# Query latent weights loaded in quarters behind the third tile, squares one block earlier, some key and query copies on ScalarE

**Profile.** How to read it: one execution, slowest core, us unless ns; L and a number is a source line. 1 busy time by engine, 2 the same in 40 slices (tenths; PEclk the granted TensorE clock), 3 DMA queues, 4 the chain that set the end, 5 groups by cost and what they waited for, 6 DMA issues and landing times.

```text
span 3219.3 us, 61465 instructions; the slowest of 8 cores (3212.6 to 3219.3 us)
## 1 busy us (share of the span) xinstructions
PE 3116.9 (97%) x25001; PEld 1929.2 (60%) x25408; DVE 1162.3 (36%) x2230; ACT 1028.9 (32%) x1227; POOL 153.3 (5%) x292
## 2 busy tenths in 40 slices
PE   5999999999999999999999999999999999999998
PEld 3555577777777777777785545444444444444444
DVE  5444454444444444444442003316133111111114
ACT  3565444444444444444452112111110000000012
POOL 1000000000000000000001110000000000000010
PEclk8999999999999999999999999999999999999999
DMA  9645300000000000000046785255443444444485
GB/s 161 100 86 99 70 8 15 15 15 15 15 15 8 8 8 8 8 8 8 2 104 107 134 148 98 46 86 95 76 79 66 79 76 75 79 73 78 79 165 169
DMA packets 49811, 208.08 MB, mean 65 GB/s; under 512 B 5888, under 2 KB 6016, under 8 KB 46336
## 3 DMA queue, kind: packets, MB, share of 16 engines
q0 software_dynamic: 41472, 174.15, 31.6%
q1 hardware_dynamic: 8064, 29.99, 2.9%
HBM read 369.85 MB, written 8.39 MB: 117 GB/s over the span
## 4 chain that ended last, share of the span: by engine, by line
PE 90%; DVE 4%; issue 3%; ACT 2%; DMA 2%; POOL 0%; DVEq 0%; SPq 0%; ACTq 0%; POOLq 0%
PE ps L312 24%; PE ps L1368 10%; PE ps L830 8%; PE ps L788 7%; PE ps L794 7%; PE ps L764 7%; PE ps L744 7%; PE ps L1245 3%; PE ps L517 3%; PE ps L1420 3%; PE ps L1152 2%; PE ps L715 1%; DMA AR<-xaT 1%; PE ps L1125 1%; PE ps L1049 1%
## 5 line engine op out<-in xcount | busy, mean ns | idle before, releaser
L806 ACT ACTIVATE AR<-ps 128x768 bf16<-128x768 f32 (+1 forms) x656 | 603.0, 919 | 669.2 <-PE ps L794 596.3
L312 PE MATMUL ps<-AR 128*128 128x512 bf16 x3502 | 780.7, 379 | 4.7 <-issue 0.4
L312 PEld LDWEIGHTS ps<-AR 128*128 128x128 bf16 x3584 | 350.4, 98 | 418.8 <-issue 2.2
L830 PE MATMUL ps<-AR 128*128 128x129 bf16 x4608 | 373.4, 221 | 7.9 <-DVE AR L769 5.2
L788 PE MATMUL ps<-AR 128*128 128x256 bf16 (+2 forms) x2176 | 358.7, 279 | 1.8 <-DVE AR L730 0.9
L794 PE MATMUL ps<-AR 128*128 128x256 bf16 (+2 forms) x2176 | 358.5, 279 | 0.0
L830 PEld LDWEIGHTS ps<-AR 128*128 128x128 bf16 x4608 | 303.7, 98 | 73.4 <-issue 10.3
L1368 PE MATMUL ps<-AR 128*128 128x512 bf16 x1506 | 340.0, 381 | 1.7 <-issue 0.2
L764 PE MATMUL ps<-AR 128*128 128x128 bf16 x4096 | 290.2, 220 | 4.4 <-DVE AR L585 3.7
L764 PEld LDWEIGHTS ps<-AR 128*128 128x128 bf16 x4096 | 260.0, 98 | 56.7 <-issue 6.7
L517 PE MATMUL ps<-AR 128*128 128x512 bf16 x964 | 262.4, 397 | 19.1 <-DVE AR L439 13.5
(11 more groups left out here) (155 smaller groups left out, 2291.7 us busy)
## 6 DMA issues: line engine op xcount, KB each, us to landing
AR<-wts POOLq DMA_DIRECT2D x256, 512.0 KB, 5.1
AR<-xaT POOLq DMA_DIRECT2D x14, 2048.0 KB, 16.1
AR<-xoT SPq DMA_DIRECT2D x16, 512.0 KB, 4.6
AR<-xo SPq DMA_DIRECT2D x8, 1024.0 KB, 9.3
y<-AR SPq DMA_DIRECT2D x16, 512.0 KB, 4.8
AR<-xaT POOLq DMA_DIRECT2D x8, 512.0 KB, 31.6
AR<-rows SPq DMA_DIRECT2D x12, 256.0 KB, 6.2
AR<-wcA POOLq DMA_DIRECT2D x4, 576.0 KB, 18.0
```

What stands on the lines that cost most here:

```text
L312: ins = h.matmul(ps[:, out_pair_b + half, :], w3[:, k, :], act3(k)[:, half * 512:(half + 1) * 512], start=(k == 0), stop=(k == 15))
L806: sc.add("act", lambda h: h.activation(out=pT[pt][:, :, 0:w], in_=ps[:, sb:sb + 2, 0:w], func=AF.Exp), reads=pregs(sb), writes=(("pT", pt),))
L830: ins = h.matmul(ps[:, ob, o:o + 129], pT[pt][:, r, i * n + (j - s["jl"]) * 128:i * n + (j - s["jl"] + 1) * 128], vaug[:, kb, :], start=(k ...
```

**Timings so far.**

- time, median: 3221.74 us
- profiled execution, its own time: 3221.04 us
- its span, slowest core: 3219.3 us
- TensorE (PE) busy: 3116.9 us (97%)
- VectorE (DVE) busy: 1162.3 us (36%)
- ScalarE (ACT) busy: 1028.9 us (32%)
- chain that ended last: PE 90%, DVE 4%, issue 3%, ACT 2%, DMA 2%

**Task.**

```python
proj = h @ w_in                       # u, v, z_a, c_q, c_kv, k_rope, z_b, q_m, z_m
...
q  = (rmsnorm(c_q,  q_norm_g)  @ w_uq ).reshape(B, S, 16, 192)   # 128 nope + 64 rope
kv = (rmsnorm(c_kv, kv_norm_g) @ w_ukv).reshape(B, S, 16, 256)   # 128 key + 128 value
k_pe = apply_rope(k_rope, cos, sin)   # shared by all heads
s = einsum('bhqd,bhkd->bhqk', q, k) * 192 ** -0.5                # causal
o = softmax(s) @ v
```

**Change tried.** The load of `wcQ` moves from ahead of tile 0 to behind tile 0 and the load of `xa` for tile 2; it is issued in four parts with regions of their own. Its scaling moves from behind tile 1 into tile 2, right before its first use (behind the copy of block 3). From tile 2 on, the square of quarter q is issued with block q-1, not q. The query copy (all heads) and the key copies of tiles 0 to 5 go from VectorE to ScalarE. No line of the diff touches the rotary scores.

```diff
-    place("wcQ", 98, 16)
+    for q in range(4):
+        place(("wcQ", q), 98 + 4 * q, 4)
...
     load_xa(1, 4)
-    sc.dma("pool", lambda h, sem: h.dma_start(out=wcq[:, :, :], in_=wcQ_d[:, :, :]).then_inc(sem, 16), "wcQ", 1, writes=("wcQ",))
...
-            sc.add("pe", mm, reads=(("xa", xb_, q), "wcQ" if is_q else ("wcA", q)), writes=pregs(bank, 1) + (() if is_q else pregs(kr, 1)))
+            sc.add("pe", mm, reads=(("xa", xb_, q), ("wcQ" if is_q else "wcA", q)), writes=pregs(bank, 1) + (() if is_q else pregs(kr, 1)))
...
             for b in range(4):
-                if b > 0:
-                    sc.add("act", lambda h, b=b: h.activation(out=sq[:, 4 * b:4 * b + 4, :], in_=xt[:, 4 * b:4 * b + 4, :], func=AF.Square),
-                           reads=(("xa", xb_, b),), writes=(("sq", b),))
+                for q in ((1,), (2,), (3,), ())[b]:
+                    sc.add("act", lambda h, q=q: h.activation(out=sq[:, 4 * q:4 * q + 4, :], in_=xt[:, 4 * q:4 * q + 4, :], func=AF.Square),
+                           reads=(("xa", xb_, q),), writes=(("sq", q),))
                 accs = [(b, 0)] + ([(4, 1)] if own and b == (3 if u == NQ_ else 0) else [])
                 for slot, is_q in accs:
+                    if is_q and u == NQ_:
+                        for q in range(4):
+                            scale_w(range(4 * q, 4 * q + 4), wcq, ("wcQ", q))
...
-                        sc.add("dve", lambda h: h.tensor_scalar(out=qn[hd % 2][:, hs], in0=ps[:, b, :], scalar1=QSC, scalar2=None, op0=ALU.mult),
+                        sc.add("act", lambda h: h.activation(out=qn[hd % 2][:, hs], in_=ps[:, b, :], func=AF.Copy, scale=QSC),
...
-                sc.add("dve", lambda h: h.tensor_copy(out=kT[:, t * 512:(t + 1) * 512], in_=ps[:, b, :]), reads=pregs(b, 1), writes=(("kT", t),))
+                if t < 6:
+                    sc.add("act", lambda h: h.activation(out=kT[:, t * 512:(t + 1) * 512], in_=ps[:, b, :], func=AF.Copy), reads=pregs(b, 1), writes=(("kT", t),))
+                else:
+                    sc.add("dve", lambda h: h.tensor_copy(out=kT[:, t * 512:(t + 1) * 512], in_=ps[:, b, :]), reads=pregs(b, 1), writes=(("kT", t),))
...
-        if u == 1:
-            scale_w(range(16), wcq, "wcQ")
+        if u == 0:
+            for q in range(4):
+                sc.dma("pool", lambda h, sem, q=q: h.dma_start(out=wcq[:, 4 * q:4 * q + 4, :], in_=wcQ_d[:, 4 * q:4 * q + 4, :]).then_inc(sem, 16),
+                       "wcQ%d" % q, 1, writes=(("wcQ", q),))
```

**Effect.** The kernel now needs 0.85% less time.

| | before | after |
|---|---|---|
| time, median, runs beside each other | 3223.2 us | 3198.32 us |
| profiled execution, its own time | 3221.04 us | 3197.91 us |
| its span, slowest core | 3219.3 us | 3196.3 us |
| ratio after to before | | 0.9915, 95% interval 0.9888 to 0.9942 |

The kernel is faster by 0.85% by the ratio, which counts one execution of the kernel before that took 3238.5 us (its other four took 3221.0 to 3224.5 us), and by 23 us (0.7%) by the profiled executions. 3198 us lies inside the forecast range, near its lower end, but the forecast gain was 14 us.

What follows compares the result with a forecast made beforehand. The prediction took loads to set the pace at the start and TensorE in attention. From 3221.7 us it took 9 for the start and 4 for the squares, zero for attention: about 3208 us, range 3197 to 3223.

Steps and rivals of the forecast that it cites:

- The start: Before tile 2: query weights moved behind x let it start near 62 us, 13 us earlier; scaling costs 5; net 9 us.
- The saving of 1 or 2 us of low clock behind the shorter stop: Start of tile 2: the shorter TensorE stop may also spare 1 or 2 us of low clock after it.
- The squares: Squares issued one block sooner remove most of the 4.6 and 2.8 us that TensorE waits for them: 4 us.
- Attention: 128 copies, about 0.67 us each, go from VectorE to ScalarE, under half busy: zero, give or take a few us.
- The strongest way to the other side: Attention: copies between ScalarE's exponentials delay scores; if half cost TensorE 0.67 us, 43 us, giving 3251 us; no own chance.
- late weights help the later tiles: Tiles after tile 2, rival from the experiments, not the prediction: later weights bring every x earlier; 20 us or more; no chance given.

**Why the forecast had the right direction and half the size.**

The measured gain of 23 us (3221.04 to 3197.91 us in the profiled executions; ratio 0.9915) comes for the most part from two stalls of TensorE in the first 400 us. Its larger part, 13 us, comes from issuing the squares one block sooner: ScalarE squares a tile's x for the norm, TensorE stood still until it could sum these squares, and behind about half of these stops it then ran at half clock. With that part alone the kernel before went to 3208.6 us (ratio 0.9959, 0.9942 to 0.9977).

- **The start: right.** The forecast said that the third tile (tile 2) waits for its x because the query weights stand ahead of it in the load queue, that tile 2 would start near 62 us, and that 9 us net would be left. It started at 61.83 us on core 4, where it had started at 73.14. The scaling of the query weights, now ahead of the query matmuls inside tile 2, gave part of it back: from the last latent matmul of the tile to the end of the query matmuls it took 8.3 us, where 8.9 was forecast and 3.6 without the scaling. Net at the end of tile 2: 7.6 us on average over the cores. With the weights put back in their old place, the kernel took 3205.3 us, so they bring 7.0 us. Named in the row of waits was the scaling on VectorE; the late x was found by asking when the other input of the same matmuls had landed (74.6 us on core 6, where the scaling ended at 74.9). Load order and place of the scaling were not tried apart.
- **The saving of 1 or 2 us of low clock behind the shorter stop: about 1 us.** On core 4 the first matmuls of tile 2 ran at a granted clock of 0.50 for 5.7 us before (73.1 to 78.8 us) and for 3.4 us after (62.3 to 65.7 us). The low clock also came back behind the new stop of 2.6 us for the scaling: 12 query matmuls take 4.32 us, 0.36 us each where 0.22 us is usual. There it cost nothing that shows, because the last four query matmuls still waited 0.61 us for the scaling.
- **The squares: the step that failed.** "Most of the 4.6 and 2.8 us that TensorE waits for them: 4 us" took the row of waits as the whole price, and then a discount. They were worth 13 us. On core 4 the stops for squares fell from 8.7 us (eight stops) to 2.4 us (two) between 100 and 420 us, 6.3 us. Most of the rest is the granted clock: behind four of the eight stops, 1.8 to 2.4 us after their end, TensorE ran for 3.4 us at 1.2 instead of 2.4 GHz, and after the change behind one. Half of their length, which is what they cost, is 6.8 us before and 1.7 us after, 5.1 us less. The two together are 11.4 us; the same core gained 12.4 us from the end of tile 2 to tile 15. As a mean of the eight cores the stops fell by 6.6 us and the low clock cost 5.2 us less, 11.8 of the 12.6 us gained there; the last microsecond is not traced.
- **That the low clock hangs on the stops** was shown by adding stops: with the last square held back behind block 3, the last of a tile's four blocks, fourteen stops of 3.6 us added 48 us of waiting and 85 us of time, 2.6 us of low clock for each stop on top. The expectation for that run, 1.7 us, was too small: on core 4 the clock fell inside every one of the fourteen stops and stayed low for 7 us or more, while in the kernel before it fell behind half of the stops and came back after 3.4 us. The 80 small matmuls that sum the squares do not lower the clock by themselves: the kernel after runs them without a stop ahead of them, at a granted clock of 1.00 from 180 to 340 us on core 4.
- **Attention: nearly right.** Zero was forecast for 128 copies moved from VectorE to ScalarE. Moving them alone gave a ratio of 0.9991 (0.998 to 1.0001), and TensorE's one wait from 420 us on (core 4), 5.2 us for the value copies, stayed 5.2 us. Just ahead of that, TensorE's waits for the first head's key copies fell from 1.9 to 0.4 us, and by its first scores attention had gained 2.2 us. The strongest way to the other side, copies delaying the exponentials, did not happen: the scores waited 0.8 us for exponentials in both kernels.
- **That late weights help the later tiles** was the rival for the unforeseen part, and it fell: with the weights alone, the four cores that were read had gained 6.8 us at the end of tile 2 and 6.0 us at tile 15.

The section "HAM oscillation — how this bites in real kernels" of the Trainium skill's page "TensorE: Matmul & The Clock Gate" describes a kernel whose stops between bursts of matmuls send the clock low, and reckons the loss as half of the time spent there. The trace agrees in kind, with 0.50 granted from 171 to 174 us behind a stop of 2.95 us and 1.7 us lost by it. But not every stop brought such a stretch here: on core 4 four of the eight stops for squares did. A forecast made with the page in mind would at least have looked for half-clock stretches behind the stops.

What stays open: 13 us (squares), 7 us (weights) and about 2 us (copies, by the start of the first scores) make 22 of the 23. The last microsecond is within what single cores differ from each other.

**What to carry to other kernels.**

A stop of TensorE can cost more than its row of waits says: look at the length of the same matmul right before and right behind it, and sum the granted clock over the stage, before a wait of one or two microseconds is written off. When a wait names the engine that ran last, ask when the other inputs landed; one load moved behind another in a shared queue, with the scaling that needs it, was worth 7 us here. Moving copies off an engine on which TensorE barely waits brings little, however much busy time it moves: 85 us moved, and about 2 us came of it, at the one place where TensorE did wait for these copies.

**What was not expected of the hardware.**

The low clock after a stop does not always come, nor always last the same. In the kernel before, on core 4, a stop of 2.95 us left the clock at its higher level for another 2.3 us, through 80 small matmuls, and then it was low for 3.4 us; a stop of 0.5 us at 274 us was followed by just such a stretch, and one of 1.6 us at 142 us by none. Cores with the same program differed: half of the time at the low clock between 100 and 340 us was 5.1 us on core 4, with 8.1 us of stops for squares, and 11.9 us on core 6, with 6.8 us of stops. With stops of 3.6 us at the end of every tile the same sum was 32 to 35 us on all eight cores, part of it inside the stops, where it costs nothing.
